# Delta rule squares in 64-column tiles: one decoder layer on eight cores

### What is the reference?

```python
CHUNK, DN_HEADS, DN_DK, DN_DV = 64, 4, 128, 128

def gated_delta_rule(q, k, v, beta, logdecay, s0):
    ...
    G = jnp.cumsum(gc, axis=-1)
    diff = G[..., :, None] - G[..., None, :]
    decay_mat = jnp.where(tril, jnp.exp(jnp.where(tril, diff, 0.0)), 0.0)
    kk = jnp.einsum('nbhid,nbhjd->nbhij', kc, kc)
    A = jnp.where(strict, bc[..., :, None] * kk * decay_mat, 0.0)
    M = A + jnp.eye(C, dtype=jnp.float32)
    rhs = jnp.concatenate([(bc * eG)[..., None] * kc, bc[..., None] * vc], axis=-1)
    sol = lax.linalg.triangular_solve(M, rhs, left_side=True, lower=True, unit_diagonal=True)
    Wc, Uv = sol[..., :DK], sol[..., DK:]
    ...
    def step(S, xs):
        w_, uv_, q_, aqk_, eg_, egc_, kt_ = xs
        U = uv_ - jnp.einsum('bhck,bhkv->bhcv', w_, S)
        o = eg_[..., None] * jnp.einsum('bhck,bhkv->bhcv', q_, S) + jnp.einsum('bhij,bhjv->bhiv', aqk_, U)
        S = egc_[..., None, None] * S + jnp.einsum('bhck,bhcv->bhkv', kt_, U)
        return S, o
```

### Which lines change?

Where a square held 128 rows of 128 columns, two chunks on its diagonal, it now holds 128 rows of 64 columns: rows 0 to 63 are one chunk, rows 64 to 127 the other. Masks and the tiles of decay, A and inverse are half as wide. Decay rows are made by products of the log decay with the triangular mask instead of transposes of its running sum, with a sixth product for the queries, and the chunk totals come from two further small products in `gg`. Keys, the coupling products, W and U are computed one 64-row block at a time. Outputs of a pair of token tiles lie in two PSUM banks that are read by one instruction for `d1`, `y1`, `d2`, `y2` and `wt`; each U bank is copied by its own. A transpose turns two heads at once. `skip` entries in the plan only align bank numbers.

```diff
-        ("xt", 0, 1), ("d1", 0, 1), ("xt", 1, 2), ("d1", 1, 2), ("xt", 2, 3), ("d1", 2, 3), ("xt", 3, 4), ("d1", 3, 4), 1, ("y1", 0, 4), ("vt", 0, 4), ("x1", 0, 4), ("d2", 0, 4), ("vt", 4, 5), 1,
-        ("y2", 0, 4), ("qn", 0, 1), 1,
-        ("wt", 0, 5), ("uv", 0, 5), ("aqk", 0, 1), ("sws", 0, 1), ("ws", 0, 1), 1, ("so", 0, 1), ("sku", 0, 1), ("ku", 0, 1), 1]
+        ("xt", 0, 1), ("xt", 1, 2), ("d1", 0, 4), 1, ("y1", 0, 4), ("vt", 0, 4), ("x1", 0, 2), ("d2", 0, 4), ("vt", 4, 5), ("skip", 0, 1), 1,
+        ("y2", 0, 4), ("qn", 0, 1), ("skip", 1, 2), 1,
+        ("wt", 0, 5), ("skip", 2, 3), ("uv", 0, 9), ("aqk", 0, 1), ("sws", 0, 1), ("ws", 0, 1), 1, ("so", 0, 1), ("sku", 0, 1), ("ku", 0, 1), 1]
...
-    decay = at("decay", "x", [P, TILES, HEADS, P])
-    yinv = at("inverse_t", "x", [P, TILES, HEADS, P])
+    decay = at("decay", "x", [P, TILES, HEADS, CHUNK])
+    yinv = at("inverse_t", "x", [P, TILES, HEADS, CHUNK])
...
+    def two_banks(stage, i):
+        b = REC_BANKS + PRODUCT_AT[stage, i] % REC_BANKS
+        return flat[:, 512 * b:512 * (b + 2)].rearrange("p (b c) -> p b c", c=512)
...
@@ gg @@
-            product(out[:, UNITS:2 * UNITS], same, rhs).then_inc(S("gg"), 1)
+            product(out[:, UNITS:2 * UNITS], same, rhs)
+            for c in range(2):
+                of_chunk = same[:, CHUNK * c:CHUNK * c + 1].broadcast_to([P, P])
+                ins = product(out[:, (2 + c) * UNITS:(3 + c) * UNITS], of_chunk, rhs)
+            ins.then_inc(S("gg"), 1)
...
@@ grow @@
-            each_head(out, lambda o, h: T.transpose(o, gcol[:, t, h:h + 1].broadcast_to([P, P]), ident)).then_inc(S("grow"), 1)
+            if t == TILES:
+
+                for k, cols in enumerate((slice(CHUNK, P), slice(0, CHUNK))):
+                    for h in range(HEADS):
+                        o = (HEADS * k + h) * CHUNK
+                        ins = product(out[:, o:o + CHUNK], ld[:, LAST - 1 + k, h:h + 1].broadcast_to([P, P]), triu[:, cols])
+                ins.then_inc(S("grow"), 1)
+                return
+            for h in range(HEADS):
+                for c in range(2):
+                    ins = product(out[half_rows(c), h * CHUNK:(h + 1) * CHUNK], ld[:, t, h:h + 1].broadcast_to([P, CHUNK]),
+                                  triu[:, half_rows(c)])
+            ins.then_inc(S("grow"), 1)
...
@@ kk @@
-            each_head(out, lambda o, h: product(o, kf[:, h, tile_cols(t)], kf[:, h, tile_cols(t)])).then_inc(S("kk"), 1)
+            for h in range(HEADS):
+                for c in range(2):
+                    keys = kf[:, h, t * P + CHUNK * c:t * P + CHUNK * (c + 1)]
+                    ins = product(out[half_rows(c), h * CHUNK:(h + 1) * CHUNK], keys, keys)
+            ins.then_inc(S("kk"), 1)
...
@@ xt, x1; d1, d2; y1, y2 @@
-            each_head(out, lambda o, h: T.transpose(o, yinv[:, t, h], ident)).then_inc(S("xt"), 1)
...
-            each_head(out, lambda o, h: product(o, a16[:, t, h], yinv[:, t, h])).then_inc(S("d1"), 1)
...
-            each_head(out, lambda o, h: product(o, xinv[:, t, h], dmat[:, t, h])).then_inc(S("y1"), 1)
...
+            for t, pair, a in head_pairs(2 * p):
...
+                both = yinv[:, t, 2 * pair:2 * pair + 2].rearrange("p h j -> p (h j)")
+                ins = T.transpose(out[:, 2 * a:2 * a + P], both, ident)
...
+        def down(stage, k, a_part):
+
+            outs = free_two(stage, k)
+            for t, pair, a in head_pairs(k):
+                for side in range(2):
+                    h = 2 * pair + side
+                    for c in range(2):
+                        ins = product(outs[c][half_rows(side), a:a + CHUNK], a_part[half_rows(c), t, h], yinv[half_rows(c), t, h])
+            ins.then_inc(S(stage), 2)
+
+        def across(stage, k):
+
+            outs = free_two(stage, k)
+            for t, pair, a in head_pairs(k):
+                for c in range(2):
+                    for side in range(2):
+                        rows = half_rows(side)
+                        ins = product(outs[side][half_rows(c), a:a + CHUNK], xinv[rows, t, pair, c], dmat[rows, t, pair, c])
+            ins.then_inc(S(stage), 2)
...
@@ wt, uv @@
-            each_head(out, lambda o, h: product(o, kth[:, t, h], yinv[:, t, h])).then_inc(S("wt"), 1)
...
+                for h in range(HEADS):
+                    a = (HEADS * i + h) * CHUNK
+                    for c in range(2):
+                        ins = product(outs[c][:, a:a + CHUNK], kth[half_rows(c), t, h], yinv[half_rows(c), t, h])
...
-            each_head(out, lambda o, h: product(o, yinv[:, t, h], vb[:, t, h])).then_inc(S("uv"), 1)
+            for h in range(HEADS):
+                for c, out in enumerate(outs):
+                    rows = half_rows(c)
+                    ins = product(out[rows, h * P:(h + 1) * P], yinv[rows, t, h], vb[rows, t, h])
+            ins.then_inc(S("uv"), len(outs))
...
@@ ScalarE @@
+        def copy_down(stage):
+
+            def f(k):
+                if k % 2:
+                    return
+                act.wait_ge(S(stage), k + 2)
+                dst = dmat[:, k:k + 2].rearrange("p t q c n -> p c (t q) n")
+                src = two_banks(stage, k)[:, :, 0:2 * P].rearrange("p c (g n) -> p c g n", n=CHUNK)
+                A_(dst, src, ACT.Copy).then_inc(taken_by(stage), 2)
+            return f
...
+        def uv(k):
+
+            rows = half_rows(k)
+            act.wait_ge(S("uv"), min(2 * (k // 2) + 2, UV_BANKS))
+            A_(vb[rows, k // 2], heads(bank("uv", k)[rows]), ACT.Copy).then_inc(taken_by("uv"), 1)
```

More of the change, by code:

```diff
@@ L169 @@
 FF2_BANK = 2 * REC_BANKS - 2
-READERS = {"grow": (("grow_act", 1),), "ws": (("u_new", 1),), "ku": (("state_new", 1),), "sws": (("su_new", 1),),
+PAIRED = ("d1", "y1", "d2", "y2", "wt", "uv")
+for _p in PAIRED:
+    assert all(PRODUCT_AT[_p, k] % 2 == 0 for k in range(0, 4, 2))
+READERS = {"gg": (("gg_taken", 1), ("gate_act", 3)), "grow": (("grow_act", 1),), "ws": (("u_new", 1),), "ku": (("state_new", 1),), "sws": (("su_new", 1),),
            "sku": (("sstate_new", 1),), "kt": (("kth", 1),), "sc": (("att_exp", 1),)}
@@ L177 @@
 NPAR = sum(w for _, w in WIDTHS)
-CONST_WIDTHS = [("ident", P), ("not_before", P), ("not_upto", P), ("triu", P), ("same", P), ("mask16", P), ("off16", P),
-                ("off32", P), ("mask32", 32), ("ident16", BLK), ("fold", 8)]
+CONST_WIDTHS = [("ident", P), ("not_before", CHUNK), ("not_upto", P), ("triu", P), ("same", P), ("mask16", CHUNK), ("off16", CHUNK),
+                ("off32", CHUNK), ("mask32", 32), ("ident16", BLK), ("fold", 8)]
 CONST = {n: sum(w for _, w in CONST_WIDTHS[:i]) for i, (n, _) in enumerate(CONST_WIDTHS)}
@@ L227, in build @@
     vb = at("values_by_token", "vb", [P, TILES, HEADS, P])
-    decay = at("decay", "x", [P, TILES, HEADS, P])
-    yinv = at("inverse_t", "x", [P, TILES, HEADS, P])
-    a_all = at("a_all", "x", [P, TILES, HEADS, P], 10)
-    a16 = at("a16", "x", [P, TILES, HEADS, P], 20)
+    decay = at("decay", "x", [P, TILES, HEADS, CHUNK])
+    yinv = at("inverse_t", "x", [P, TILES, HEADS, CHUNK])
+    a_all = at("a_all", "x", [P, TILES, HEADS, CHUNK], 10)
+    a16 = at("a16", "x", [P, TILES, HEADS, CHUNK], 20)
     a32 = at("a_in_32", "x", [P, UNITS, 32], 30)
     wt = at("w_t", "x", [P, TILES, HEADS, P], 20)
-    xinv = at("inverse", "xinv", [P, TILES, HEADS, P])
-    dmat = at("dmat", "memhi", [P, TILES - 1, HEADS, P])
+    xinv = at("inverse", "xinv", [P, TILES - 1, HEADS // 2, 2, CHUNK])
+    dmat = at("dmat", "memhi", [P, TILES - 1, HEADS // 2, 2, CHUNK])
     sel = at("row_selectors", "xinv", [P, BLK, P])
@@ L291, in const @@
         return cst[:, CONST[name]:CONST[name] + n]
-    ident, not_before, not_upto, triu, same = (const(n) for n in ("ident", "not_before", "not_upto", "triu", "same"))
-    mask16, off16, off32 = (const(n) for n in ("mask16", "off16", "off32"))
+    ident, not_upto, triu, same = (const(n) for n in ("ident", "not_upto", "triu", "same"))
+    not_before, mask16, off16, off32 = (const(n, CHUNK) for n in ("not_before", "mask16", "off16", "off32"))
     ident16, fold, mask32 = const("ident16", BLK), const("fold", 8), const("mask32", 32)
@@ L424, in split_chunk @@
         return slot, of(ring[BUFFER[slot]][:]), of(ring_lo[BUFFER[slot]][:]), high
-    GATE_STEPS = {"gate_act": ("exp", "ln", "eg", "etail"), "gate_dve": ("sp_ready", "sp_plus1", "ld_ready", "bg_ready")}
+    GATE_STEPS = {"gate_act": ("exp", "ln", "eglast", "eg", "etail"), "gate_dve": ("sp_ready", "sp_plus1", "ld_ready", "bg_ready")}
     def gate_step(what):
@@ L454, in build @@
     N_CONSTS = 10
+    UV_BANKS = 2 * LAST + 1
     def follow(stages, fill):
@@ L547, in caches @@
             load(ck[:], A["kT"], "cache_loaded")
-            sp_q.wait_ge(S("uv"), TILES)
+            sp_q.wait_ge(S("uv"), UV_BANKS)
             sp_q.wait_ge(S("wt"), TILES)
@@ L899, in free, with free_two @@
         def free(stage, i):
-            k = PRODUCT_AT[stage, i]
-            if k >= REC_BANKS:
```

(187 more changed lines are left out.)

9 lines of the change are left out of this document (1 added, 8 removed).

### What does the profiler show before the change?

One profiled execution on the slowest core, in us unless ns is written; L12 is line 12 of the kernel. 1 busy time (PEld: TensorE's weight loads), 2 busy tenths in 40 slices (PEclk: granted clock), 3 DMA queues, 4 the chain that ended last, 5 costly groups with the idle time before them and its releaser, 6 DMA issues.

```text
span 406.4 us, 7388 instructions; the slowest of 8 cores (404.4 to 406.4 us)
## 1 busy us (share of the span) xinstructions
PE 392.9 (97%) x2916; PEld 312.8 (77%) x2916; DVE 228.3 (56%) x403; ACT 210.6 (52%) x377; POOL 116.7 (29%) x125
## 2 busy tenths in 40 slices
PE   8999979999999999999999999999999999999992
PEld 3699969999958889669998374998784677676761
DVE  1568985666673351433282312144117799898954
ACT  2549599755883646022572112233117686777731
POOL 3031420029999998952400010051000000000000
PEclk9999988999999999999999999999999999999998
DMA  7982230596873021573299999997699999999960
GB/s 179 316 269 88 104 105 2 159 308 185 272 229 95 20 85 32 171 212 106 57 269 334 335 337 339 327 341 252 171 288 282 299 323 339 320 343 337 339 114 29
DMA packets 18082, 88.52 MB, mean 218 GB/s; under 512 B 4416, under 2 KB 6720, under 8 KB 8064
## 3 DMA queue, kind: packets, MB, share of 16 engines
q1 hardware_dynamic: 18048, 88.05, 69.2%
HBM read 86.80 MB, written 1.24 MB: 217 GB/s over the span
## 4 chain that ended last, share of the span: by engine, by line
PE 92%; DVE 4%; DMA 2%; ACT 1%; issue 1%; SPq 0%; DVEq 0%
PE bank L780 41%; PE bank L913 17%; PE bank L735 14%; PE bank L743 9%; PE bank L749 5%; DMA x<-xT 2%; PE bank L808 1%; DVE ring_lo L1618 1%; DVE values L1644 1%; PE bank L956 1%; PE bank L950 1%; PE bank L944 1%; PE bank L1002 1%; PE bank L1212 0%; PE bank L1124 0%
## 5 line engine op out<-in xcount | busy, mean ns | idle before, releaser
L1618 DVE TENSOR_TENSOR ring_lo<-ring,ff_hi 128x2048 fp32r<-128x2048 f32 x28 | 63.6, 2289 | 8.1 <-ACT ff_hi L1336 8.0
L1336 ACT ACTIVATE ff_hi<-ring 128x2048 fp32r<-128x2048 f32 x28 | 53.2, 1912 | 9.5 <-PE bank L780 9.5
L1336 ACT ACTIVATE w_hi<-ring 128x1024 fp32r<-128x1024 f32 x24 | 24.9, 1054 | 53.2 <-PE bank L780 24.7
L619 POOL TENSOR_TENSOR ring_lo<-ring,w_hi 128x1024 fp32r<-128x1024 f32 x10 | 23.8, 2384 | 53.4 <-ACT w_hi L1336 53.4
L780 PE MATMUL bank<-x_hi,w_hi 128*128 128x260 f32 x128 | 38.2, 299 | 0.0
L780 PE MATMUL bank<-x_hi,ring_lo 128*128 128x260 f32 x128 | 37.2, 291 | 0.0
L780 PE MATMUL bank<-x_lo,w_hi 128*128 128x260 f32 x128 | 37.2, 291 | 0.0
L612 POOL TENSOR_TENSOR conv_out<-conv_out,conv_tap 128x408 f32<-128x408 f32 x30 | 32.5, 1083 | 2.4
L1618 DVE TENSOR_TENSOR ring_lo<-ring,w_hi 128x1024 fp32r<-128x1024 f32 x14 | 16.9, 1224 | 26.1 <-ACT w_hi L1336 25.8
L735 PE MATMUL bank<-x_own,ring 128*128 128x96 f32 (+1 forms) x256 | 30.0, 274 | 0.0
L735 PEld LDWEIGHTS bank<-x_own,ring 128*128 128x128 f32 x256 | 29.5, 192 | 0.0
(11 more groups left out here) (339 smaller groups left out, 903.3 us busy)
## 6 DMA issues: line engine op xcount, KB each, us to landing
ring<-w SPq DMA_DIRECT2D x75, 1024.0 KB, 8.6
x<-xT SPq DMA_DIRECT2D x4, 544.0 KB, 9.8
ring<-w SPq DMA_DIRECT2D x2, 512.0 KB, 8.1
mem<-memT SPq DMA_DIRECT2D x1, 1024.0 KB, 10.5
cache_k<-kT SPq DMA_DIRECT2D x1, 1024.0 KB, 24.3
cache_v<-v SPq DMA_DIRECT2D x1, 1024.0 KB, 26.8
consts<-cst SPq DMA_DIRECT2D x1, 540.0 KB, 9.5
g<-g SPq DMA_DIRECT2D x1, 288.0 KB
```

Source lines behind the costliest of these rows:

```text
L619: G.tensor_tensor(low, w, high.bitcast(f32), sub).then_inc(low_made(n)[0], 1)
L1336: A_(high, w, ACT.Copy).then_inc(S("w_hi"), 1)
L1618: TT(low, w, high.bitcast(f32), sub).then_inc(low_made(n)[0], 1)
```

### How long did it take before?

| What | Value |
|---|---|
| median of 3 runs | 408.59 us (407.87 to 409.22) |
| profiled execution, its own time | 408.23 us |
| its span, slowest core | 406.4 us |
| spans of the cores | 404.4 to 406.4 us |
| mean granted TensorE clock, by die | 0.995 and 0.990 |
| PE busy | 392.9 us |
| DVE, ACT, POOL busy | 228.3, 210.6, 116.7 us |
| chain that ended last | PE 92%, DVE 4%, DMA 2% |
| inverse stages (`xt` to `uv`), slowest core | start at 119.8, end at 155 us |

### Did it help?

Run time went down by 1.3%.

The changed kernel took 403.53 us (median; 403.11 to 403.85) against 408.59 us before. The ratio is 0.987, 95% interval 0.9854 to 0.9887: 5.1 us faster. Some executions fell in a slower state of the chip (one of five here, at 430.72 us); the medians count them, the ranges and ratios do not. Spans of the eight cores went from 404.4 to 406.4 us down to 399.4 to 402.1 us.

What follows compares the result with a forecast made beforehand. TensorE was taken as the bound. Decay rows +3.6, keys -0.4, inverse -5.2, transposes -1.8, W and U +0.7, chunk totals +0.4 and U copies +1 gave -1.7 us: 407.0 us, range 402.0 to 413.5.

Steps and rivals of the forecast that it cites:

- That TensorE bounds this part: Where the change acts, TensorE has almost no idle time; its matmuls are busy 392.9 of 406.4 us.
- lighter copies and masks buy nothing by themselves: Copies and masks on the other engines hide behind TensorE between 78 and 155 us, so halving them gains nothing.
- a gain reaches the end: Time saved on TensorE shortens the whole kernel, as everything later follows it; -1.7 us in all.
- The inverse products: Four products, 32 records each (3.5 us) become 64 at 35 ns (2.2 us): -5.2 us together.
- Keys and decay rows: Small records at 50 ns: keys 4.4 to 4.0 us, -0.4; decay rows 2.2 to 5.8 us, +3.6.
- Sixteen transposes fewer: The changed kernel needs sixteen transposes fewer on TensorE: -1.8 us.
- W and U: 40 records each become 72, at 60 and 72 ns, taking 4.3 and 5.2 us: +0.7 us.
- 1 us for the copies: Nine half-bank copies for U, each 0.6 us on ScalarE, may hold TensorE up: +1 us.
- The strongest way to the other side: Records cost 62 ns whatever their size: inverse +1.9, decay and keys 1.8 us more, about 415 us; chance of slower 0.35.

Runs made afterwards that it cites:

- column pairs: Changed kernel with inverse products reordered so neighbours share the row tile and alternate between the two column tiles: 405.65 us, ratio 0.9931 to the kernel before.
- row pairs: Changed kernel with inverse products reordered so neighbours share the column tile and alternate between the two row tiles: 404.66 us, ratio 0.991 to the kernel before.

### Why was the prediction right in its direction and too small in its size?

**The main cause.** The change is worth 5.1 us (403.53 against 408.59 us) because TensorE, which bounds this part, runs products in different row and column tiles of its array at the same time, and the diagonal 64x64 blocks fit such tiles. The four stages that couple the blocks of the inverse went from 14.6 to 6.1 us. With the very same products ordered one tile after the other in those stages the kernel took 408.2 us, ratio 0.9992 to the kernel before: the whole net gain was gone (4.4 us of it inside the inverse stages; the clock of two cores fell as well), though the copies on ScalarE and the masks on VectorE and GpSimd were as light as in the changed kernel. With every touched stage ordered that way it took 410.94 us, ratio 1.0066, slower than before the change. Nor is it only that one record's weight load hides behind another's matmul: that could at best halve the 41 ns of a record alone, to 20 ns (an estimate), and four tiles in rotation reach 15.

**That TensorE bounds this part, that lighter copies and masks buy nothing by themselves, and that a gain reaches the end: held.** The time from the chunk totals to the query-key products fell by 5.1 us on the mean of the cores, and the kernel's time by 5.1 us. With only the inverse products reordered the kernel keeps every lighter copy and gains nothing. After the change TensorE bounds the part less fully: it had no wait in the inverse stages before and has 3.3 us of them now.

**The inverse products, predicted at 35 ns a record, 5.2 us less: right mechanism, too small.** They run at 15 to 18 ns, and the four stages are 8.5 us shorter with their waits. A small record alone costs 41 ns (64 of them in 2.62 us), in two overlapping tiles 24 ns, whether the tiles differ in rows or columns, and in four tiles 15 to 18 ns. A stage of 3.68 us fell to 2.62 by the smaller size and to 1.57 by overlap, waits included: half and half. Over the four stages that is 14.6, 10.4 and 6.1 us. The size's share of 4.2 us only pays for what the rest of the change costs (decay rows, totals, W, U and the stages around them); the net gain is the overlap's.

**Keys and decay rows, predicted at 50 ns a record: too dear.** They run at 32 ns in two column tiles. The keys are 1.9 us shorter, not 0.4, and the decay rows 2.3 us longer, not 3.6. Decay rows lose in any case, because a transpose is one record and the product in its place is two, and because 16 new records load full 128-column weights.

**Sixteen transposes fewer, predicted 1.8 us less: this step missed.** The transpose stages are 0.2 us shorter, waits included. TensorE now waits in them: 0.67 us for the first inverse of the third tile on VectorE, 0.48 us for VectorE ahead of the second round of products; without these 1.15 us they would be 1.4 us shorter. Before, the products of one tile stood between two transposes, and there was no wait; now all four tiles are turned before the first product. That this order uncovers the waits was not tested.

**W and U (the inverse applied to keys and to values), predicted 0.7 us more, and 1 us for the copies: about right, 1.5 us.** Copying 64 rows is no cheaper than copying 128 (592 against 597 ns), so nine copies of U take 5.3 us of ScalarE where five took 3.0, and TensorE waits for them (0.47 us in the middle of U).

**Not foreseen: about 1.2 us around the new stages.** A projection slice of sixteen records took 1.76 us behind full-width products and 1.91 to 1.96 us behind 64-column ones; the four stretches of slices behind decay rows and keys lost 0.15 to 0.26 us each. The Trainium skill, page TensorEngine Tiling (Array Packing), section Key Properties, says that changing the tiling mode drains TensorE. The trace agrees in part: full-width slices lost those 0.15 to 0.26 us, but a slice in two column tiles behind the 64x64 products took 1.87 us against 1.86 before. A wait of 0.29 us for VectorE at the first row product is also new; its cause I did not settle.

**The strongest way to the other side, 62 ns for a record whatever its size: false.** That figure came from records of 256 moved columns in four tiles; 15 ns was reached with 64.

The terms that were too pessimistic add to some 6 us (3.3 for the inverse, 1.5 and 1.3 for keys and decay rows), the largest being the 35 ns for a record of the inverse in four tiles, which took 15 to 18. The optimistic ones add to 2.6 (1.6 for the transposes and about 1 around the stages). Together they turn the forecast of -1.7 into about -5.1 us, and 407.0 into 403.53 us. That the forecast was no further off is in part luck: errors of 6 and 2.6 us had opposite signs.

The Trainium skill, page TensorE: Matmul & The Clock Gate, part 3 on packing small matmuls, says that several matmuls run concurrently in the same array, and lists speedups for tiles packed along rows, along columns and along both. The trace agrees: 41 ns alone, 24 ns in two, 15 to 18 ns in four. The same part says that a weight load overlaps running matmuls only where the row group differs. By that limit column pairs should be slower than row pairs, as every record here has its own load; both took the same 1.56 us for 64 records, so for these products the measurement does not bear it out.

### What carries over to other kernels?

Where a square is block-diagonal and TensorE is the limit, cut it so that neighbouring instructions lie in different row and column tiles, and order them so: the same products cost 41 ns a record in one tile after the other and 15 to 18 ns in rotation, and without the rotation this rewrite was no gain at all. Price the rest separately: full-width weights (W, the query decay rows) gain little or lose, replacing a transpose by a product doubles its records, full-width products behind 64-column ones lost up to 0.26 us at each change, and half-height copies cost as much as full ones. When the products get faster than the copies, the short waits between stages become the next limit: 0.2 to 0.7 us each, 3.6 us in all here (3.3 in the inverse stages and 0.3 ahead of the first row product).

### What did the hardware show that was not expected?

- In four 64x64 tiles fp32 records, each with its own weight load, follow one another at 15 ns, far below the 62 ns that sixteen four-tile records of 256 columns had shown.
- The granted clock can fall as U (`uv`) starts, around a wait of TensorE for ScalarE, on some cores and not on others. In the changed kernel, with a wait of 0.34 us there, no core fell. With the same 0.34 us and the inverse products one tile after the other, two of eight cores fell, and with those in column pairs one; each took 1.3 us more. With W and U ordered block by block the wait is 0.72 us, and all eight cores fell (on core 5 the clock was 0.54 and 0.61 in two stretches of 2 us, some 3.5 us at the lower level, 1.2 GHz), but with every stage ordered that way, and the same 0.72 us, only three did. What decides it was not tested; a comparison of two orders by a few executions can be off by that 1.3 us.
- Between 58 and 66 us, after a wait of 2.9 us, the clock is at its lower level for a stretch that differs from core to core (before the change from none on core 3 to some 7 us on core 5), before and after the change alike: the chunk totals start at 67.6 to 70.1 us before and 67.5 to 70.3 us after. A single core's times from before that point can thus mislead by 2 us; the means, 68.80 and 68.77 us, do not differ.
